# Loading an expert's down weights in eight chunks of 128 rows instead of four of 256

**Profiler page.** The page is one execution under the profiler, slowest core; times in us unless marked ns, Lnnn a source line. Parts: engine busy times, 40 slices in busy tenths (PEclk is TensorE's granted clock), DMA queues, the critical chain, the costliest instruction groups (busy, mean ns, idle before and its releaser), DMA issues.

```text
span 2331.4 us, 43745 instructions
## 1 busy us (share of the span) xinstructions
PE 2105.5 (90%) x16968; PEld 1033.4 (44%) x16968; DVE 810.7 (35%) x1839; ACT 266.7 (11%) x584; POOL 139.4 (6%) x203
## 2 busy tenths in 40 slices
PE   4999999999969999995999999999999999999980
PEld 3455565555643444443344443443443444434430
DVE  0277767778753000034221222222121221212215
ACT  2112211121122000010100100010000100100000
POOL 0001111111110000010000000000000000000003
PEclk8799999999979999995999999999999999999995
DMA  9173332333232222452899999999999999999974
GB/s 296 37 232 109 110 106 73 108 115 101 68 113 55 81 74 70 137 202 87 315 392 384 386 394 384 392 381 381 392 375 380 393 376 388 382 380 392 374 291 180
DMA packets 217803, 576.23 MB, mean 247 GB/s; under 512 B 18503, under 2 KB 150631, under 8 KB 166055
## 3 DMA queue, kind: packets, MB, share of 16 engines
q1 hardware_dynamic: 195680, 540.69, 63.7%
q0 software_dynamic: 6112, 21.76, 3.0%
q10 hardware_dynamic: 15975, 13.30, 1.7%
HBM read 550.17 MB, written 25.51 MB: 247 GB/s over the span
## 4 chain that ended last, share of the span: by engine, by line
PE 57%; SPq 13%; DMA 11%; DVE 9%; issue 7%; ACT 1%; POOL 1%; DVEq 0%; ACTq 0%; POOLq 0%
PE ps L1350 27%; PE ps L1630 16%; PE ps L1652 9%; DMA ring<-in_w_down_dram 9%; SPq L440 7%; DVE c L982 2%; SPq L449 2%; SPq L444 2%; SPq L454 1%; PE ps L1457 1%; SPq L311 1%; DMA h_rows<-yT 1%; PE ps L1639 1%; POOL ring L601 1%; DVE ring L959 1%
## 5 line engine op out<-in xcount | busy, mean ns | idle before, releaser
L1630 PE MATMUL ps<-ring,hT 128*32 128x512 f32 x6336 | 701.9, 597 | 10.9 <-DMA ring<-in_w_gate_up_dram 9.8
L1350 PE MATMUL ps<-hT,ring 128*128 128x512 f32 x1024 | 450.2, 598 | 0.0
L1630 PEld LDWEIGHTS ps<-ring,hT 128*32 128x32 f32 x6336 | 198.1, 110 | 459.6 <-issue 423.5
L1652 PE MATMUL ps<-ring,seg 128*32 128x256 f32 x6336 | 354.2, 382 | 20.1 <-DMA ring<-in_w_down_dram 16.5
L1350 PEld LDWEIGHTS ps<-hT,ring 128*128 128x128 f32 x1024 | 195.2, 192 | 237.9 <-issue 237.1
L1652 PEld LDWEIGHTS ps<-ring,seg 128*32 128x32 f32 x6336 | 219.2, 110 | 144.4 <-issue 22.2
L1272 DVE TENSOR_TENSOR hT<-ps,bgu 128x512 f32<-128x512 f32 x99 | 67.9, 686 | 353.8 <-PE ps L1630 353.8
L982 DVE SCALAR_TENSOR_TENSOR c<-ring,pcur,c 128x512 f32<-128x512 f32 x232 | 155.5, 743 | 0.0
L832 ACT ACTIVATE mm<-hT 128x256 f32<-128x256 f32 x99 | 44.6, 451 | 739.4 <-DVE hT L1274 739.4
L1264 DVE CAST tok<-ps 96x1 int32<-96x1 f32 x34 | 5.3, 155 | 334.0 <-PE ps L1350 334.0
L1350 PE MATMUL ps<-ring,hT 128*128 128x256 f32 x512 | 111.8, 379 | 0.0
(11 more groups left out here) (233 smaller groups left out, 1415.7 us busy)
## 6 DMA issues: line engine op xcount, KB each, us to landing
ring<-in_w_gate_up_dram SPq DMA_DIRECT2D x264, 1024.0 KB, 24.2
ring<-in_w_down_dram SPq DMA_DIRECT2D x132, 1024.0 KB, 26.0
ring<-in_w_ada_dram SPq DMA_DIRECT2D x24, 1024.0 KB, 8.9
ring<-in_w_in_dram SPq DMA_DIRECT2D x48, 512.0 KB, 4.7
ring<-in_w_in_dram SPq DMA_DIRECT2D x16, 1024.0 KB, 5.4
item_rows<-zs ACTq DMA_DIRECT2D x132, 96.0 KB
bgu<-in_b_gate_up_dram SPq DMA_DIRECT2D x132, 64.0 KB, 22.3
ring<-decay_rows SPq DMA_DIRECT2D x8, 1024.0 KB, 7.1
```

The source lines that it names most:

```text
L1350: last = T.matmul(out_, lhs(k), rhs(k), start=(k == 0), stop=(k == n - 1))
L1630: last = T.matmul(ps[j * GT:(j + 1) * GT, g, :], xT[:, k, g * GT:(g + 1) * GT], gu[:, k, j * GUW:(j + 1) * GUW], start=(k == 0), stop=(k = ...
L1652: last = T.matmul(ps[j * GT:(j + 1) * GT, 3 + g // 2, (g % 2) * DW:(g % 2 + 1) * DW], hidT[:, k % 2, g, k // 2, :], dn[:, k, j * DW:(j + 1 ...
```

**Starting point.**

| what | value |
|---|---|
| median of 3 runs | 2327.31 us |
| profiled execution, its own time | 2333.17 us |
| its span in the trace | 2331.4 us |
| mean granted TensorE clock | 0.955 |
| TensorE matmul busy | 2105.5 us, 90% of the span |
| down matmuls (L1652) | 6336, 354.2 us |
| gate_up matmuls (L1630) | 6336, 701.9 us |
| loads of down weights (L444) | 132 of 1024 KB |
| loads of gate and up weights (L440) | 264 of 1024 KB |
| bytes moved by DMA | 576.23 MB, mean 247 GB/s |

**Reference program.**

```python
def expert_block(args):
    tok, wt, e = args
    xb = hf[tok]
    hid = clamped_swiglu(xb @ w_gate_up[e] + b_gate_up[e])   # w_gate_up (32, 1024, 2048)
    out = hid @ w_down[e] + b_down[e]                        # w_down (32, 1024, 1024)
    return out * wt[:, None].astype(out.dtype)
```

**Modification.** Each load of down weights brings 128 consecutive rows, one per partition, with a semaphore of its own; there are eight per expert. The refill of a chunk waits for one k-tile instead of two, and the transposes take halves of the hidden columns instead of even and odd ones.

```diff
-        dn_in = [sem(f"dn_in{k}") for k in range(NC)]
+        dn_in = [sem(f"dn_in{k}") for k in range(KT)]
...
             def load_dn(e, k):
-                sp.dma_start(dn[:, 2 * k:2 * k + 2, :], w_down[0][bass.ds(e, 1), k * 2 * P:(k + 1) * 2 * P, :]
-                             .rearrange("a (p b) n -> (a p) b n", b=2)).then_inc(dn_in[k], 16)
+                sp.dma_start(dn[:, k, :], w_down[0][bass.ds(e, 1), k * P:(k + 1) * P, :].rearrange("a p n -> (a p) n"))\
+                    .then_inc(dn_in[k], 16)
...
-                    for k in range(NC):
+                    for k in range(KT):
                         load_dn(0, k)
...
             def refill_dn(i, done):
                 e = sp.value_load(eid[0:1, bass.ds(i, 1)], min_val=0, max_val=NE - 1)
-                for k in range(NC):
-                    sp.wait_ge(dn_pe, KT * done + 2 * k + 2)
+                for k in range(KT):
+                    sp.wait_ge(dn_pe, KT * done + k + 1)
                     load_dn(e, k)
...
-                        last = T.transpose(ps[:, 5 + a, g * P:(g + 1) * P], hid[:, g, a::2], ident[:, :])
+                        last = T.transpose(ps[:, 5 + a, g * P:(g + 1) * P], hid[:, g, a * P:(a + 1) * P], ident[:, :])
...
             def down(i, first=False):
                 for k in range(KT):
-                    if k % 2 == 0:
-                        pe.wait_ge(dn_in[k // 2], 16 * (i + 1))
+                    pe.wait_ge(dn_in[k], 16 * (i + 1))
```

**Effect.** The kernel now needs 0.53% more time.

The changed kernel takes 2332.40 us (median of 20 runs, 2325.45 to 2370.7) and the kernel before 2324.39 us (20 runs, 2296.78 to 2334.76). The ratio is 1.0053, 95% interval 1.0036 to 1.0070, that is about 12 us slower (8 to 16); the two medians alone differ by 8 us. The longest execution of the changed kernel, 2370.7 us, fell into a slower state of the chip (mean granted clock 0.927 instead of 0.957) and stays out of the ratio.

A forecast was written before the change was run, and what follows sets the result against it. The prediction took the full DMA queue to bound the expert loop; to a base of 2327 us it added 6 us, half of at most 11 us for the added packets, giving 2333 us, range 2314 to 2358 us.

The forecast's parts named there:

- The queue sets the loop's end: Expert loop, about 1100 to 2255 us: DMA engines full throughout, TensorE idling about 4% for weights from 1700 us.
- A packet costs a fixed time: DMA loads: a straight line through 47.1 ns (1 KB) and 302.7 ns (8 KB) gives about 10.6 ns fixed per packet.
- The sum: Down-weight loads in the expert loop: 16,896 added packets cost at most 11 us, half counted, so 2327 + 6 = 2333 us.
- Slower way: Expert loop: the loss from 433 to 385 GB/s is paid per packet, adding 51 us, 2378 us; chance of slower 0.33.
- Faster way: Late expert loop: TensorE's waits are partly for whole 1 MB chunks; halving these gives back some 15 us; chance of faster 0.13.
- The transposes cost nothing: Hidden rows in the expert loop: the new order keeps six transposes of the same shapes, so no visible cost.

**Why the range held and the size of the cost was missed.**

The main cause of the slowdown, ratio 1.0053 or some 12 us: in the expert loop the DMA engines are full all the time (DMA share 1.02 before and after), and the change brings the down weights in 4 KB packets instead of 8 KB ones, which take full engines longer for the same bytes. Undisturbed, two packets of 4 KB take 318 ns, one of 8 KB 309 ns. That packets cost by themselves is shown by kernels that change little else. With all expert weights in 4 KB packets and the number of loads unchanged, the kernel took 2338.51 us, ratio 1.0067 (1.0040 to 1.0095). With the down weights in eight loads of 512 KB it took 2344.41 us when these had 2 KB packets, ratio 1.0081 (1.0052 to 1.0111), and 2324.49 us when they had 8 KB packets, 1.0002 (0.9983 to 1.0021). With all weights in loads of half the size but 8 KB packets it took 2327.87 us, 1.0016 (0.9993 to 1.0039). How much of the 12 us of the change is packets is less sure: some 5 us by these runs, and the rest is open.

- *The queue sets the loop's end: right.* While TensorE sets the pace, an item takes 33.76 us in the changed kernel and 33.87 us before; later in the loop, when it waits for weights, 35.5 to 36.3 us in both. From the first item's hidden transposes to the last's, two profiles of the changed kernel have 1127.6 and 1127.3 us, two of the kernel before 1125.7 and 1117.7 us, though TensorE's own work became a little shorter.
- *A packet costs a fixed time, about 10.6 ns by a line through 1 KB and 8 KB runs: right, a little high.* The packet records give 9 ns. The 302.7 ns of an 8 KB packet came from slices of 433 GB/s; its records have 309 ns. The Trainium skill, "DMA: Bandwidth & Descriptors", section "Why small descriptors are slow (HBM only)", says that the engine's internal bus has a fixed overhead for every packet. The trace agrees that there is a fixed part, those 9 ns, and shows it still at 4 KB; what it is made of no run here shows.
- *The sum, half of 11 us for the added packets and nothing else: this is the step that missed.* It had 6 us, because the 1 KB reads might be slow for other reasons; the change cost 12 us (8 to 16). At the full price of the records, 16,896 packets that each became two, at 9 ns over 16 engines, are 9.5 us, and the semaphore packets of 132 more loads, which the sum left out, 1.2 us: together 10.7 us, near the 12. But the full price was not paid where only the packets were changed. In four loads of 1 MB as before, the 4 KB runs cost at most 5 us of the 9.5 (ratio 0.9997, 0.9973 to 1.0022); with three times as many, 16 us (9 to 22) of 28.5. So half was about the size of what packets cost alone, though no row stood behind the reason for it, and some 6 us had no term. The forecast of 2333 us met the measured 2332.4 us in part by luck: its base, 2327.31 us from three runs, was 3 us above the 2324.39 us of twenty, which made up for a part of the missing cost (and by the medians alone the change is 8 us).
- *Slower way, 51 us, if the loop's loss against the free queue is paid per packet: did not come.* On the mean over the loop two 4 KB packets of down weights took 2 x 180 = 360 ns where one of 8 KB had taken 335, but the 8 KB packets of the other weights, twice as many, fell from 335 to 326 ns. An expert has 512 of the former and 1024 of the latter, so by the records an added packet costs 25 - 2 x 9 = 7 ns, and not 48; what is lost to sharing goes by bytes, by and large.
- *Faster way, 15 us from finer chunks: did not come.* TensorE's matmuls waited 16.5 us for down weights before and not at all after, but those for gate and up weights waited 39.0 us instead of 9.8 us. In this full queue a chunk that comes sooner only moved the wait to the next one. With the finer chunks but the coarse waits of before, the waits stood at 19.3 and 7.9 us and the kernel took 2332.01 us, ratio 1.0050 (1.0026 to 1.0074); the changed kernel beside it took 2332.93 us, 1.0061 (1.0034 to 1.0087). So the finer waits neither cost nor gave anything that these intervals can show, and 15 us they would show.
- *The transposes cost nothing: a small miss to the good side.* They got cheaper: reading 128 neighbouring columns instead of every second one, a weight load of a hidden row block takes 140 ns instead of 209 ns, and while TensorE set the pace an item took 33.76 us instead of 33.87 us. Ten items of that are 1 us, and an item that ends sooner only brings the wait for the queue nearer.

What stays open is the split of the 12 us. The 4 KB runs of the down weights in 1 MB loads showed 0.9997 (0.9973 to 1.0022), half-size loads of 8 KB runs 1.0002 (0.9983 to 1.0021), and the two together 1.0050 to 1.0061. With all expert weights treated so, three times the dose, packets alone cost 16 us, loads alone 4 us and both 22 us. A third of that is 5 us (3 to 7) for packets, 1 us (0 to 3) for loads and 7 us (5 to 10) for both; the last overlaps the 12 us (8 to 16) of the change. Packets are shown to cost, loads to cost at most little, and of the waits no cost is seen; whether the rest is chance, or a cost that the down loads have only as they stand in the change, the runs do not tell.

**What to carry to other kernels.**

Where the DMA share is full, judge a new layout of a load by the size of its contiguous runs: a finer chunk removes the wait that it aims at, but the next load in the queue inherits it, with the extra packets on top. Take the price of a packet from undisturbed stretches of the trace and multiply it out over the engines, but take that as an upper estimate until a kernel with a larger dose shows how much of it is paid: here it was 16 us of 28.5, and 19 of 30. And see how far one execution lies from the next before a pair of profiles is compared: here both spans were equal although the medians differ by 8 us, and a rate in GB/s is as much that execution's as the kernel's.

**What the runs showed of the hardware.**

- Half-size loads cost little here: 396 more loads, ratio 1.0016 (0.9993 to 1.0039). The Trainium skill, "DMA: Bandwidth & Descriptors", section "Measured (HBM→SBUF, 128 partitions, SWDGE, issued from GpSimd)", advises loads of at least 1 MiB; behind a full queue of loads issued from SyncE these runs show little of what that would save.
- Packets of 2 KB cost less than their records say: in the loop the fastest tenth took 84 ns, four of them 27 ns more than one of 8 KB, 30 us over the run with the semaphore packets; the kernel with the down weights in such packets lost 19 us (12 to 26). The DMA share rose from 1.02 to 1.03 meanwhile, so a part of the added packet time overlaps.
- A stride of two floats in what TensorE loads as weights costs time: 209 against 140 ns for 128 columns, at a granted clock of 1.00. The kernel with only 4 KB runs in 1 MB loads and the hidden columns by halves has 140 ns too.

The line of the hidden transposes, from 1200 to 2200 us, before and after (ns: min/median/max):

```profile
L1639 PEld LDWEIGHTS ps<-ident,hT x168: 194/209/219, 1229.2 to 2179.4; 128*128 128x128 f32 x168
```

```profile
L1639 PEld LDWEIGHTS ps<-ident,hT x168: 137/140/143, 1227.1 to 2180.0; 128*128 128x128 f32 x168
```
